# Keys, values and P V as f32 products behind a resident fold, in an encoder block on eight cores

**Profiler page.** How to read it: one execution, slowest core, us unless ns; L and a number is a source line. 1 busy time by engine, 2 the same in 40 slices (tenths; PEclk the granted TensorE clock), 3 DMA queues, 4 the chain that set the end, 5 groups by cost and what they waited for, 6 DMA issues and landing times.

```text
span 695.3 us, 10952 instructions; the slowest of 8 cores (684.5 to 695.3 us)
## 1 busy us (share of the span) xinstructions
PE 586.4 (84%) x4194; PEld 555.2 (80%) x4194; DVE 483.5 (70%) x759; ACT 380.1 (55%) x772; POOL 131.7 (19%) x67
## 2 busy tenths in 40 slices
PE   0399697899678798787899998987889999999993
PEld 0289696869678787676799898976889999999993
DVE  2556657566993788779988889137499999874334
ACT  5468236534466655554598844544466666665420
POOL 0016400000012585679500024200000000000000
PEclk9999888989899999967799999996999999999998
DMA  8999730705603566543100024330566766555421
GB/s 272 310 336 303 215 90 1 232 10 160 205 29 103 172 211 213 169 146 117 54 2 1 1 90 154 124 119 1 147 247 213 242 213 212 182 171 176 171 91 61
DMA packets 28567, 103.71 MB, mean 149 GB/s; under 512 B 3937, under 2 KB 4706, under 8 KB 27106
## 3 DMA queue, kind: packets, MB, share of 16 engines
q1 hardware_dynamic: 28514, 103.00, 46.2%
HBM read 101.94 MB, written 1.05 MB: 148 GB/s over the span
## 4 chain that ended last, share of the span: by engine, by line
PE 59%; DVE 19%; DMA 8%; ACT 7%; issue 7%; DVEq 0%; SPq 0%; ACTq 0%
PE ps L86 15%; PE ps L87 14%; PE ps L88 14%; DMA x_pair<-in_x_pairs 5%; DVE p_lo L1035 3%; PE ps L1178 2%; PE ps L1387 2%; PE ps L1319 2%; DVE fold L846 2%; DVE w_lo L339 2%; PE ps L1389 2%; PE ps L1388 2%; PE ps L1371 2%; PE ps L1372 2%; DMA w_st<-in_w_stream 1%
## 5 line engine op out<-in xcount | busy, mean ns | idle before, releaser
L339 DVE TENSOR_TENSOR w_lo<-w_st,w_hi 128x1024 fp32r<-128x1024 f32 x90 | 113.4, 1271 | 52.9 <-ACT w_hi L336 52.5
L86 PE MATMUL ps<-h_hi,w_hi 128*128 128x260 f32 x480 | 140.3, 292 | 9.9 <-DVE h_lo L1106 4.8
L87 PE MATMUL ps<-h_lo,w_hi 128*128 128x260 f32 x480 | 138.9, 289 | 0.0
L88 PE MATMUL ps<-h_hi,w_lo 128*128 128x260 f32 x480 | 138.3, 288 | 0.0
L336 ACT ACTIVATE w_hi<-w_st 128x1024 fp32r<-128x1024 f32 x106 | 110.4, 1050 | 15.0 <-DMA w_st<-in_w_stream 14.9
L86 PEld LDWEIGHTS ps<-h_hi,w_hi 128*128 128x128 f32 x480 | 93.5, 195 | 13.2 <-issue 6.0
L87 PEld LDWEIGHTS ps<-h_lo,w_hi 128*128 128x128 f32 x480 | 93.5, 195 | 1.7
L88 PEld LDWEIGHTS ps<-h_hi,w_lo 128*128 128x128 f32 x480 | 93.7, 195 | 0.0
L339 POOL TENSOR_TENSOR w_lo<-w_st,w_hi 128x1024 fp32r<-128x1024 f32 x16 | 38.2, 2385 | 251.0 <-ACT w_hi L336 251.0
L1035 DVE TENSOR_TENSOR p_lo<-p_f,p_hi 128x260 fp32r<-128x260 f32 x128 | 75.3, 611 | 11.1 <-ACT p_hi L684 10.4
L1205 PE MATMUL ps<-pos,fold 128*128 128x132 f32 x256 | 40.5, 326 | 33.5 <-DVE fold L846 33.5
(11 more groups left out here) (211 smaller groups left out, 1472.0 us busy)
## 6 DMA issues: line engine op xcount, KB each, us to landing
w_st<-in_w_stream SPq DMA_DIRECT2D x106, 512.0 KB, 3.6
ada_st<-in_w_ada SPq DMA_DIRECT2D x28, 512.0 KB, 4.4
x_pair<-in_x_pairs SPq DMA_DIRECT2D x8, 1024.0 KB, 15.9
xt_st<-in_x_t SPq DMA_DIRECT2D x16, 512.0 KB, 6.0
ada_early<-in_w_ada SPq DMA_DIRECT2D x12, 512.0 KB, 19.3
ada_late<-in_w_ada SPq DMA_DIRECT2D x8, 512.0 KB, 5.6
pos<-in_pos SPq DMA_DIRECT2D x1, 1056.0 KB
x_own<-in_x_own SPq DMA_DIRECT2D x1, 1040.0 KB, 12.3
```

The costliest lines, as they stand in the source:

```text
L86: pe.matmul(out, w_hi, x_hi, start=first, stop=False)
L87: pe.matmul(out, w_hi, x_lo, start=False, stop=False)
L88: return pe.matmul(out, w_lo, x_hi, start=False, stop=last)
L339: self.engine.tensor_tensor(w_lo[u][:], w_st[u][:], w_hi[u][:], ALU.subtract)\
```

**Old kernel.**

- median of 3 runs: 696.7 us (693.3 to 698.3)
- span of the profiled execution, slowest core: 695.3 us (cores 684.5 to 695.3)
- PE busy: 586.4 us, 84%
- PE weight load busy: 555.2 us, 80%
- DVE busy: 483.5 us, 70%
- ACT busy: 380.1 us, 55%
- GpSimd busy: 131.7 us, 19%
- moved by DMA: 103.7 MB

**Computes.**

```
h = rms_norm(x, g1) * (1 + scale1) + shift1          # x: 2048 x 1024
z = h @ w_in                                         # q 512 | k 128 | v 128 | f 512 | gates 2 x 1024
q, k = rope(rms_norm(q)), rope(rms_norm(k))          # 8 query heads, 2 key/value heads of 64
y_attn = softmax(q k^T / 8) v @ w_attn_branch
y_four = real(fft2(f)) @ w_fourier_branch            # over positions and 128 channels, 4 groups
x = x + gate1 * rms_norm((g_a * y_attn + g_f * y_four) @ w_out)
h = rms_norm(x, g2) * (1 + scale2) + shift2
a, b = split(conv3(h @ w_up))                        # 2 x 2816
x = x + gate2 * rms_norm((gelu(a) * b) @ w_down)
# shift1 .. gate2 = silu(c) @ w_ada + b_ada: six parts of 1024
```

**Modification.**

- The x pairs get eight resident buffers and are folded in place; only five modulation blocks are loaded between them. TensorE runs 40 small products on a buffer of ones first. The product with the odd row is 128 rows deep (zeros but one).
- Keys/values are one f32 product per block with the gained f32 weights, and stand ahead of the queries, which stand ahead of the Fourier channel products. Twelve half banks take their outputs. v stays f32.
- The gain of q and k is folded into wider rotation tables, so the rotation has fewer, wider steps.
- Attention works on pairs of key tiles: four fp32r score products, one Exp of 2 x 260 columns, two f32 P V products. The high and low parts of P are gone.
- All modulation sums are on DVE; those of three parts run during attention, and their closing products stand after it. The square sum of the own tokens is added up on GpSimd, with one product in place of eight.

```diff
+XT = 7
+KV_SLOTS = 12
+N_MID, N_LATE = 2 * KD, (PARTS - 1) * KD
+ADA_EARLY, ADA_MID, ADA_LATE = 5, 5, 2
+LAUNCH_FILL = 40
+PAIRS = NT // 2
+STEPS = NH * PAIRS
+S_SLOTS, S_AHEAD, PF = 3, 2, 4
...
     # sync: order of the loads
         x_load(0)
+        sp.dma_start(c_col[:], io["c"]).then_inc(s_c, 16)
         for name, dst in (("pos", pos), ("odd", odd)):
             sp.dma_start(dst[:], io[name]).then_inc(s_tab, 16)
+        x_load(1)
+        for i in range(2, NPAIR - 1):
+            ada_load(i - 2)
             x_load(i)
-            ada_load(2 * i - 2)
-            ada_load(2 * i - 1)
-        w_load(W_F)
+        x_load(NPAIR - 1)
...
+        sp.dma_start(wkv_st[:], io["w_kv"]).then_inc(s_wkv, 16)
+        for n in range(NPAIR - 3, KD):
+            ada_load(n)
+        for t in range(XT - 2):
+            xt_load(t)
         sp.dma_start(xo[:], io["x_own"]).then_inc(s_xo, 16)
...
     # vector: the fold
             for a, op in enumerate((ALU.add, ALU.subtract)):
-                dve.scalar_tensor_tensor(folds[i % len(folds)][:, a, :], x_st[i % len(x_st)][:, 1, :], rb, xs_a[i % 2][:], ALU.mult, op)\
-                    .then_inc(s_fold, 1)
-            if 2 * i < KD:
-                ada(2 * i)
-                ada(2 * i + 1)
+                if a:
+                    dve.wait_ge(s_fold, 2 * i + 1)
+                dve.scalar_tensor_tensor(x_st[i][:, a, :], x_st[i][:, 1, :], rb, xs_a[i % 2][:], ALU.mult, op).then_inc(s_fold, 1)
...
     # tensor
+        def filler(n, bank):
+            for _ in range(n):
+                pe.matmul(ps[:, bank, 384:512], ones[:], ones[:], start=True, stop=True)
+        filler(LAUNCH_FILL, 7)
...
         for t in range(NT):
-            pe.wait_ge(s_xtl, t + 1)
+            pe.wait_ge(s_xt[t % XT], 16 * (t // XT + 1))
+            if t >= KV_SLOTS:
+                pe.wait_ge(s_kvt, 2 * (t // 2) - KV_SLOTS + 2)
+            elif t % 2 == 0:
+                pe.wait_ge(s_glo, t // 2 + 1)
             for k in range(KD):
-                m = product3(pe, ps[:, KV_BANKS[t % 4], 0:2 * P], xt_hi[t % XT][:, k, :], xt_lo[t % XT][:, k, :], wkv_hi[:, k, :], wkv_lo[:, k, :],
-                             k == 0, k == KD - 1)
+                if t == 0:
+                    pe.wait_ge(s_wkg, k + 1)
+                m = pe.matmul(kv_out(t), xt[t % XT][:, k, :], wkv[:, k, :], start=k == 0, stop=k == KD - 1)
             m.then_inc(s_kv, 1)
...
         def scores(s):
-            keys, bank = slice(j * P, (j + 1) * P), ps[:, s % S_BANKS, 0:T]
-            pe.matmul(bank, k1[:, h // 4, keys], q1[:, h, :], start=True, stop=False)
-            pe.matmul(bank, k2[:, h // 4, keys], q2[:, h, :], start=False, stop=True).then_inc(s_qk, 1)
+            for a in range(2):
+                keys, bank = slice((2 * j + a) * P, (2 * j + a + 1) * P), ps[:, 2 * (s % S_SLOTS) + a, 0:T]
+                pe.matmul(bank, k1[:, h // 4, keys], q1[:, h, :], start=True, stop=False)
+                m = pe.matmul(bank, k2[:, h // 4, keys], q2[:, h, :], start=False, stop=True)
+            m.then_inc(s_qk, 1)
         def values(s):
-            hi, bank = two(v_hi, 1 + 2 * n), ps[:, 5 + h % 2, 0:T]
-            pe.matmul(ps[:, 7, 0:T], two(v_lo, 1 + n), p_hi[:, s % PH, :], start=first, stop=last)
-            pe.matmul(bank, hi, p_hi[:, s % PH, :], start=first, stop=False)
-            pe.matmul(bank, hi, p_lo[:, s % PH, :], start=False, stop=last).then_inc(s_pv, 1)
+            for a in range(2):
+                e = 1 + 2 * (NKV * (2 * j + a) + h // 4) - h % 2
+                m = pe.matmul(acc_of(h), v[:, e:e + 2, :].rearrange("p e d -> p (e d)"), p_f[s % PF][:, a, :],
+                              start=j == 0 and a == 0, stop=j == PAIRS - 1 and a == 1)
+            m.then_inc(s_pv, 1)
...
     # scalar, in attention
-            act.activation(p_f[s % PF][:], ps[:, s % S_BANKS, 0:T], ACT.Exp, scale=HD ** -0.5).then_inc(s_exp, 1)
-            if s and not high_on_dve(s - 1):
-                p_high(s - 1)
+            b = 2 * (s % S_SLOTS)
+            act.activation(p_f[s % PF][:], ps[:, b:b + 2, 0:T], ACT.Exp, scale=HD ** -0.5).then_inc(s_exp, 1)
...
     # vector, in attention
-            if s:
-                p_low(s - 1)
+            for n in range(N_MID, N_LATE):
+                if ada_at(n, s):
+                    ada(n)
```

More of the change, by code:

```diff
@@ L151, in program @@
     KB = 1024
+    x_st = [at(f"x_pair{i}", i * 8 * KB, [P, 2, D]) for i in range(NPAIR)]
     k1 = at("k_hi_lo", 0, [P, NKV, S], F32R)
     k2 = at("k_hi_one", 16 * KB, [HD + 1, NKV, S], F32R)
[L155 to L159, removed]
@@ L169, in program @@
-    A_H = A_Q + 16640
+    wkv = at("wkv", 16 * KB, [P, KD, 2 * P])
+    v = at("v", 32 * KB, [P, 4 * NT + 1, HD])
+    A_G = 32 * KB + 16640
+    g_hi, g_lo = (at(f"g_{n}", A_G + i * 8448, [P, KD, 2 * KP], F32R) for i, n in enumerate(("hi", "lo")))
+    q1 = at("q_hi_hi", A_G, [P, NH, T], F32R)
+    q2 = at("q_lo_max", A_G + 8320, [HD + 1, NH, T], F32R)
+    A_P = A_G + 16896
+    pos = at("pos", A_P, [P, NPAIR, 2 * KP])
+    pq, shift_bc = at("pq", A_P, [P, NG, 2 * KP]), at("shift_bc", A_P + 4224, [P, KD, P])
@@ new lines, in program @@
+    A_S = A_P + 8448
+    xs_a = [at(f"x_scaled{i}", A_S + i * 4 * KB, [P, D]) for i in range(2)]
+    w_scratch = at("sq_scratch", A_S + 8 * KB, [P, D])
+    own_sq = at("own_sq", A_S, [P, KD, T])
+    kv_t = [at(f"kv_t{i}", A_S + i * 2048, [P, 2, 2 * P]) for i in range(3)]
+    k_sq, k_rot, k_tmp = (at(n, A_S + 6144 + i * 1024, [P, 2, P]) for i, n in enumerate(("k_sq", "k_rot", "k_tmp")))
+    k_t = at("k_t", A_S + 9216, [P, 2, NKV, P], F32R)
+    o_f, o_rec = at("o_f", A_P, [P, NH // 2, T]), at("o_rec", A_P + 3 * 4160, [P, T])
@@ new lines, in program @@
+    o_hi, o_lo = (at(f"o_{n}", A_P + (1 + i) * 4160, [P, NH // 2, T], F32R) for i, n in enumerate(("hi", "lo")))
+    A_W = A_S + 12 * KB
+    wkv_st = at("wkv_st", A_W, [P, KD, 2 * P])
+    xt = [at(f"xt{i}", o, [P, KD, P]) for i, o in enumerate([A_W + (2 + i) * 4 * KB for i in range(XT - 2)] + [24 * KB, 28 * KB])]
+    gates = at("gates", A_W - KB, [P, 2 * KD, T])
+    q_z = [at(f"q_z{i}", A_W + i * 2 * KB, [P, FW]) for i in range(len(QT))]
+    q_sq, q_rot = (at(n, A_W + (6 + 2 * i) * KB, [P, FW]) for i, n in enumerate(("q_sq", "q_rot")))
@@ L197, in program @@
[L197 to L200, removed]
+    p_f = [at(f"p_f{i}", A_H + i * 2 * T * 4, [P, 2, T]) for i in range(PF)]
+    a_early = [at(f"ada_early{i}", A_H + i * 4 * KB, [P, D]) for i in range(ADA_EARLY)]
+    a_mid = [at(f"ada_mid{i}", o, [P, D]) for i, o in enumerate([A_W + (16 + 4 * i) * KB for i in range(MID_FIRST)]
+                                                               + [A_H + 8320 + i * 4 * KB for i in range(ADA_MID - MID_FIRST)])]
@@ L202, in program @@
+    a_late = [at(f"ada_late{i}", i * 4 * KB, [P, D]) for i in range(ADA_LATE)]
+    acc0, acc1, acc2 = (at(f"ada_acc{i}", o, [P, D]) for i, o in enumerate((A_H + 5 * 4 * KB + 128, 0, A_H + 8320 + 8 * KB)))
+    a_acc = (acc0, acc1, acc0, acc2, at("ada_acc3", A_P + 13 * KB + 256, [P, D]), acc0)
     y_hi, y_lo = (at(f"y_{n}", i * 8320, [P, KD, T], F32R) for i, n in enumerate(("hi", "lo")))
@@ L344, in ada_load @@
         def ada_load(n):
[L345 to L348, removed]
+            part, k, (u, filled) = ADA_ORDER[n // KD], n % KD, ada_slot(n)
+            if filled > 1:
+                sp.wait_ge(s_adv, n - (ADA_EARLY if n < N_MID else ADA_MID if n < N_LATE else ADA_LATE) + 1)
             sp.dma_start(ada_st(n)[:], io["w_ada"][k][:, part * D:(part + 1) * D]).then_inc(s_ast[u], 16)
@@ L415, in sync @@
-        for n in range(4 * KD - ADA_SLOTS, N_LATE):
-            ada_load(n)
+        sp.dma_start(ident[:], io["ident_d"]).then_inc(s_cst3, 16)
+        for n in range(KD + 4, 2 * KD):
+            ada_load(n)
+        xt_load(XT - 1)
+        for t in range(XT, NT):
+            xt_load(t)
+            if t - XT < SLOTS:
+                w_load(t - XT)
+            if t == XT:
+                sp.dma_start(chan[:], io["chan"]).then_inc(s_cst3, 16)
+                sp.dma_start(delta[:], io["delta"].broadcast_to([P, 2 * KP])).then_inc(s_cst3, 16)
+                sp.dma_start(b_gate[:], io["b_gate"]).then_inc(s_cst3, 16)
+                sp.dma_start(conv[:], io["conv"]).then_inc(s_cst3, 16)
+                sp.dma_start(mask[:], io["mask"].broadcast_to([P, 2])).then_inc(s_cst3, 16)
@@ L417, in sync @@
+        for n in range(SLOTS, W_B + SLOTS):
+            w_load(n)
+            if n == W_G + SLOTS + UNITS_FROM:
+                sp.wait_ge(s_qT, 4 * len(QT))
+                for m in range(N_MID, N_MID + MID_FIRST):
+                    ada_load(m)
+        for m in range(N_MID + MID_FIRST, N_LATE):
+            ada_load(m)
         for n in range(W_B + SLOTS, NW):
@@ L465, in gpsimd @@
                 pool.tensor_copy(k2[0:HD, :, cols], k1[0:HD, :, cols]).then_inc(s_k2, 1)
-        for n in range(N_SCALED, N_LATE):
-            ada(n)
         low.upto(W_UP + 1)
```

(143 more changed lines are left out.)

747 lines of the change are left out of this document (248 added, 499 removed).

**Estimate beforehand.** TensorE was to set attention's pace: gates begin near 165 us, take 80, attention runs from near 245 to 337, and the rest, about 290 less some 3 us, brings about 624 us, range 604 to 650.

**Effect.** Run time went down by 5.0%.

The kernel after took 661.4 us (median of 4 runs, 657.7 to 665.1) against 697.5 us before: ratio 0.9495, 95% interval 0.943 to 0.956. It is 36 us faster; the forecast was 624 us, with a range of 604 to 650, so about half of the forecast gain of 73 us came. Ratios leave out executions in which the cores of a die ran markedly slower than the rest at a lower clock.

The account below looks back on a forecast made before the run.

Parts of the forecast that it names:

- The attention stage: Attention from near 245 to near 337 us: TensorE sets the pace, 1.38 us per pair of key tiles, 92 us.
- The price of an fp32r product: TensorE product price: five fp32r products take 0.60 us, 0.12 us each, so three cost 0.36 us.
- That of an f32 product: TensorE product price: an f32 product of 256 columns takes 3.62/8 = 0.45 us.
- The step that called DVE "nearly full": Kernel before, first two heads and their entry: 47 us at a clock of 0.64, with DVE nearly full.
- The opening's date: First stretch: key/value products, now first in line, can begin near 60 us instead of 116.3.
- the last pair of x: Opening loads: standing behind about 12 MB at 307 GB/s, it should land near 40 us instead of 58.8.
- The step that failed: From first key/value product to gates: 58 us keys/values, 16 queries, 12 Fourier, 10 small products, 12 waits; gates near 165 us.
- The key/value products: Before the gates: 128 f32 products take 58 us of TensorE instead of 46.
- The four Fourier blocks: Before the gates: Fourier products add about 12 us, with 12 us of waits counted separately.
- The gate stretch: From near 165 us to attention: 80 us instead of 85, because ACT and Pool have less to do.
- The tail: After attention: the rest, about 290 us, stays but for some 3 us of modulation sums.
- The way to the slower side: Some 24 MB of loads hold key/value and gate stretches, f32 parts cost 12 us more each: 705 us; slower chance 0.02.

**Why the prediction had the direction right and the size wrong.**

**The main cause of the 36 us.** The change took modulation sums off GpSimd and ACT, and the low parts of P off DVE, and these were in each other's way. In the kernel before, DVE's short operations on SBUF stood still while a GpSimd add of 2.4 us ran, and most of those begun during its scaling of 1.1 to 1.6 us until that ended: a low part of P took 1.10 us on average in the first 47 us of attention, and 0.42 us after GpSimd had finished. Cutting GpSimd's sums in attention to 64 of 1024 columns, with everything else as before, gave 676.6 us instead of 696.6. Cutting those of the gate stretch too, with ACT's share, gave 666.2 against 700.3. Making P V one f32 product, with GpSimd's sums left in place, gave 682.8 against 696.6. The first two remove the work from GpSimd, the third the victim from DVE; the change does both, and the gains do not add. On the slowest cores of the two profiled executions, 40 us apart, about 20 us in attention are the end of this collision, and 3 to 6 of the 11 in the gate stretch, by the run with all sums cut: TensorE's waits for DVE there fell by 3 us and the stretch by 6. The first gate block, 9 us earlier, is what the new opening and the f32 keys brought. The cut runs leave the sums out; the kernel after does them on DVE, where the lost low parts left room.

The Trainium skill, page SBUF — State Buffer, section "Who interferes with whom", states that a DVE instruction with two SBUF inputs contends with a GpSimd instruction that reads SBUF, and that between a DVE instruction in a two-port mode, which a cast can enter, and GpSimd the one that issues first keeps the shared ports for the whole instruction while the other "fully blocks". The trace agrees, and for the subtraction with two SBUF inputs too the wait was a whole one: begun just behind a GpSimd add it took 2.59 us instead of 0.42, the cast 2.47 instead of 0.29, while DVE's maximum over PSUM kept 1.22 us beside the same GpSimd work and its copies out of PSUM their 0.41 to 0.43 us.

**The attention stage was forecast well, for part of the reason.** It was said to take 92 us at 1.38 us per pair of key tiles, paced by TensorE; it took 92 us at 1.36. The price of an fp32r product, 0.12 us, from spacing on the timeline and not from the modelled duration (0.28 us), held. That of an f32 product, 0.45 us, was a little too high: it divided the 3.62 us of a row that counts the last product's duration with the spacings. From start to start it is 0.43 us at 256 columns and full clock, there and in the kernel after, and 0.44 at 260. The step that called DVE "nearly full" counted its load, 43 of 47 us, and did not ask why it was full: 24 us of it (36 low parts at 1.10 instead of 0.42 us) were time in which it stood. Three products per key tile, with GpSimd's sums in attention cut, were about as fast: attention took 92.0 us on average over the cores, against 90.8 in the kernel after.

**The opening's date was forecast well, its path less so.** The first key/value product was said to start near 60 us and started at 61.6. But the last pair of x was said to land near 40 us, and its first use comes at 45.8; and what stood right ahead of the product was the last of the eight modulation blocks of the first sum, three of which are loaded behind the pairs: it landed at 56.3 us. That the two came out 2 us apart is in part luck.

**The step that failed is the sum from there to the first gate block.** It was said to take 105 us (58 of keys and values, 16 of queries, 12 of Fourier products, 10 of small products, 12 of waits, which add up to 108) and took 132 us on the slowest core. Two terms were mis-sized:

- The key/value products took 23.4 us for the first 40 and 0.525 us for nearly each of the other 88, about 70 us and not 58, on the slowest core, because its granted clock was 0.80 from 73 to 167 us where the price came from a row at 1.00; that lies between the two levels of 1.2 and 2.4 GHz. A product of 256 columns took 0.525 us, where it took 0.43 on a core at full clock. Queries took 19 instead of 16 us for the same reason. Six of the eight cores kept 0.86 to 1.00 here, but waited there for loads of x tiles (5.2 to 7.0 us on five of them) and for keys to be turned; these started the first gate block at 183 to 187 us, the two slow ones at 192 and 194. So the clock cost some 7 us of the 27.
- The four Fourier blocks and the wait behind them took 31 us instead of 12 plus a share of the waits. 14 us of that are TensorE's waits for low parts of weights that stood in DVE's queue behind three query rotations. With these low parts put ahead of the rotations the first gate block started at 176.4 us, 17 us earlier, and the whole took 652.7 us. The whole gained 9 us and not 17, because in the gate stretch DVE then delivered the Fourier sums later than TensorE wanted them (8 us of waits), and the products there ran at a granted clock of 0.89 instead of 0.98 (4 us).

Behind both stands a path that the sum left out. Keys are biased, normed and rotated in a loop between DVE and ACT, and this loop starts only with the bias row, at 105 to 110 us, after the second modulation sum, however early the key products began; then its last four rounds take 5.8 us per pair of tiles, on the slowest core as on one at full clock. With half of the key/value products left out, at least 29 us of TensorE's work, the kernel took 645.3 us, 15 us less by the ratios, and the first gate block started 8 us earlier on the slowest core, since TensorE then waited 11 us for a load of x tiles and 9 us for turned keys. A sum of TensorE's work alone would have given up all 29.

**The gate stretch and the tail.** The gate stretch was said to take 80 us and took 79; of the 11 us gained, the reason given, less work for ACT and GpSimd, is borne out for 6 by the run with all sums cut, and the other 5 were not traced to a cause. The tail was said to be 287 us and took 291: the closing products of three modulation parts were moved from places ahead of and inside it to its start, where they take 6.1 us in the chain, while the sum had counted 3 us less.

**The way to the slower side** was told as loads holding up the key/value and gate stretches, ending at 705 us, a figure that no sum gives. On a core at full clock TensorE waited 6.7 us for a load of x tiles, and not at all on the slowest one.

**What stays open.** The launch fillers, the 40 small products ahead of the fold, did not help: without them the kernel took 656.9 us, at a granted clock of 1.00 instead of 0.87 in the fold, but the intervals of the two ratios overlap (0.931 to 0.948, 0.943 to 0.956). Cores at the higher whole-run clock took the same time with and without them (646.7 and 647.5 us), and whether they bring the lower clock about was not settled. Nor was it measured how much of the 6 us that the gate stretch lost with all sums cut is ACT's: 3 us are TensorE's waits for DVE.

**What to carry to other kernels.**

When an engine is full in a stretch, compare the mean time of its commonest operation there with the same operation elsewhere in the trace; if it is two or three times as long, look at what GpSimd is doing, before replacing the operation by a dearer one on another engine. Start the estimate of a reordered stage from the last of its inputs, for each consumer, and not from the first product that may run: key/value products started 55 us earlier brought the first gate block 9 us forward on the slowest core here. And read the order of a shared queue (here DVE: rotations, then weights) as a term of the sum of its own.

**What the runs showed of the hardware.**

- A DVE operation with two SBUF inputs, or a cast from SBUF, that began during a GpSimd add stood until the add ended: 0.42 became 2.59 us, 0.29 became 2.47 us. Of those that began during GpSimd's scaling of a block one passed at 0.42 us and the next stood until the scaling ended (0.95 to 1.26 us). And in the kernel after, where GpSimd still makes low parts of weights, one of DVE's took 3.32 us instead of 1.22, right ahead of the first gate block:

```profile
190.44 3.32 DVE L311 TENSOR_TENSOR w_lo<-w_st,w_hi 128x1024 fp32r<-128x1024 f32 x1
```

- A steady granted clock of about 0.8 on some cores of the same launch. In the profiled execution of after the two slowest had it (0.79 to 0.81), and the whole-run clocks were 0.916 on these and 0.949 to 0.958 on the other six, with spans of 654 and 656 us against 642 to 649. The stretch from 98 to 140 us on core 1, and on core 7 of the run without fillers:

```profile
98.00:140.00 42.00, 41.85 (x171) 35.38 (x170) 22.47 (x45) 20.57 (x72) 0.00 (x0) 0.79 0.28 97
```

```profile
98.00:140.00 42.00, 37.94 (x191) 32.61 (x190) 24.96 (x51) 23.99 (x84) 3.05 (x1) 1.00 0.31 106
```

The Trainium skill, page TensorE: Matmul & The Clock Gate, section "Seeing it yourself", describes a peak-current limiter that takes a whole die to 13/16 of the clock, which is 0.81, once three of its cores run dense products. The level agrees with the trace; that it takes a whole die does not, as cores 0 and 1 had it, while cores 2 and 3 of the same die stood at 1.00 from 98 to 140 us.

- f32 and fp32r have prices per product that the modelled durations hide: 0.43 against 3 x 0.12 us at 256 columns and full clock, from start to start, 20% more on TensorE for the f32 product, and no splitting elsewhere.
